# One program for the q/k projections and the pooling branch of a decoder block

**Trace summary.** The page is one execution under the profiler, slowest core; times in us unless marked ns, Lnnn a source line. Parts: engine busy times, 40 slices in busy tenths (PEclk is TensorE's granted clock), DMA queues, the critical chain, the costliest instruction groups (busy, mean ns, idle before and its releaser), DMA issues. The chain is left out here.

```text
span 3455.7 us, 53818 instructions
## 1 busy us (share of the span) xinstructions
PE 2967.0 (86%) x14990; PEld 2462.9 (71%) x14991; DVE 1694.4 (49%) x3021; ACT 1399.4 (40%) x2168; POOL 1007.8 (29%) x1244
## 2 busy tenths in 40 slices
PE   7897859997996599845867999999999999999980
PEld 6785639886784467634656888888888778888870
DVE  3200347764771344535634555555556555555536
ACT  2121126664330344421104555555555555555532
POOL 1000000000121011215742444444445445444434
PEclk9998979985998799957988999999999999999995
DMA  3343143443663321232437888888888888888855
GB/s 130 102 161 144 49 183 117 158 152 100 202 197 119 104 70 68 85 124 75 129 81 270 227 252 221 255 253 238 247 255 277 237 270 235 236 240 243 234 105 213
DMA packets 197843, 609.59 MB, mean 176 GB/s; under 512 B 35001, under 2 KB 67258, under 8 KB 168050
## 3 DMA queue, kind: packets, MB, share of 16 engines
q1 hardware_dynamic: 134482, 382.02, 31.7%
q0 software_dynamic: 55312, 186.49, 22.5%
q10 hardware_dynamic: 7952, 39.85, 2.9%
HBM read 437.88 MB, written 170.39 MB: 176 GB/s over the span
## 5 line engine op out<-in xcount | busy, mean ns | idle before, releaser
L101 PE MATMUL exp_gu<-exp_gu_hi,exp_xt_hi 128*128 x1280 | 516.1, 403 | 7.0 <-DVE exp_gu_lo L2244 5.4
L103 PE MATMUL exp_gu<-exp_gu_hi,exp_xt_lo 128*128 x1280 | 503.1, 393 | 0.0
L102 PE MATMUL exp_gu<-exp_gu_lo,exp_xt_hi 128*128 x1280 | 500.7, 391 | 0.0
L2244 DVE TENSOR_TENSOR exp_gu_lo<-exp_raw_gu,exp_gu_hi (+1 forms) x128 | 293.6, 2295 | 167.9 <-ACT exp_gu_hi L2182 167.9
L2310 POOL TENSOR_TENSOR exp_gate_tile<-exp_gate_tile 128x1 f32<-128x1 f32 x160 | 88.4, 552 | 775.1 <-DMA acc<-exp_out,exp_put_rows 553.8
L2311 POOL DMA_INDIRECT acc<-exp_out,exp_put_rows x160 | 272.1, 1700 | 32.0 <-issue 25.1
L101 PEld LDWEIGHTS exp_gu<-exp_gu_hi,exp_xt_hi 128*128 128x128 f32 x1280 | 243.4, 190 | 52.3 <-issue 7.6
L103 PEld LDWEIGHTS exp_gu<-exp_gu_hi,exp_xt_lo 128*128 128x128 f32 x1280 | 241.3, 188 | 52.3
L101 PE MATMUL exp_y<-exp_dn_hi,exp_ht_hi 128*128 x640 | 265.2, 414 | 15.5 <-ACT exp_out L2206 10.9
L102 PEld LDWEIGHTS exp_gu<-exp_gu_lo,exp_xt_hi 128*128 128x128 f32 x1280 | 242.5, 189 | 45.4
L2254 DVE TENSOR_TENSOR exp_xt_lo<-exp_tp,exp_xt_hi 128x1024 fp32r<-128x1024 f32 x161 | 197.2, 1225 | 119.1 <-ACT exp_xt_hi L2193 118.8
(11 more groups left out here) (333 smaller groups left out, 6373.7 us busy)
## 6 DMA issues: line engine op xcount, KB each, us to landing
exp_raw_gu<-in_exp_gate SPq DMA_DIRECT2D x64, 1024.0 KB, 5.5
exp_raw_gu<-in_exp_up SPq DMA_DIRECT2D x64, 1024.0 KB, 8.6
exp_raw_dn<-in_exp_down SPq DMA_DIRECT2D x64, 1024.0 KB, 11.6
qt<-qk_out ACTq DMA_DIRECT2D x12, 1024.0 KB, 6.0
kt<-qk_out ACTq DMA_DIRECT2D x12, 1024.0 KB, 6.0
attn_q_t<-qt SPq DMA_DIRECT2D x12, 1024.0 KB, 6.2
attn_k_t<-kt SPq DMA_DIRECT2D x12, 1024.0 KB, 8.4
attn_v_t<-v SPq DMA_DIRECT2D x12, 1024.0 KB, 10.4
```

The costliest lines, as they stand in the source:

```text
L101: pe.matmul(out, a_hi, b_hi, start=first, stop=False)
L102: pe.matmul(out, a_hi, b_lo, start=False, stop=False)
L103: return pe.matmul(out, a_lo, b_hi, start=False, stop=last)
L2244: dve.tensor_tensor(by_chunk(gu_lo, s, part), raw_chunk(s, part), f32(by_chunk(gu_hi, s, part)), ALU.subtract).then_inc(gu_cut, 1)
```

**Timings so far.**

- time, median of 3 (lowest to highest): 3456.03 us (3448.41 to 3460.87)
- profiled execution, its time and span: 3457.28 us, 3455.7 us
- TensorE matmul busy over the span: 2967.0 us (86%)
- VectorE, ScalarE busy over the span: 1694.4 us (49%), 1399.4 us (40%)
- q/k stage, first matmul to last: 136.0 to 312.0 us
- pooling stage, first matmul to last: 335.4 to 475.1 us
- first load of the attention stage: 486.8 us
- store of a q or k copy (1024 KB), issue to landing, median: 6.0 us

**Computes.**

```python
def hybrid_mixer(h, w_in, pool_w, pool_scale, w_out):
    B, T, _ = h.shape                      # T = 2048, D = 1024
    proj = h @ w_in
    q, k, v, p = jnp.split(proj, [ATTN_WIDTH, 2 * ATTN_WIDTH, 3 * ATTN_WIDTH], axis=-1)   # 512 columns each
    heads = lambda a: a.reshape(B, T, ATTN_HEADS, HEAD_DIM)
    attn = dilated_attention(heads(q), heads(k), heads(v)).reshape(B, T, ATTN_WIDTH).astype(h.dtype)
    pool = multiscale_pool(p, pool_w, pool_scale)
    return jnp.concatenate([attn, pool], axis=-1) @ w_out

def multiscale_pool(p, pool_w, pool_scale):
    ...
    for g, w in enumerate(POOL_WINDOWS):   # 2, 4, 8, 16, one window per group of 128 channels
        upper = cs0[:, 1:, g]
        lower = jnp.pad(cs0[:, :T + 1 - w, g], ((0, 0), (w - 1, 0), (0, 0)))
        count = jnp.minimum(pos + 1.0, float(w))[None, :, None]
        outs.append((upper - lower) / count - grp[:, :, g])
    pooled = jnp.stack(outs, axis=2)
    mixed = jnp.einsum('btgc,gcd->btgd', pooled, pool_w.astype(jnp.float32))
    return (mixed.reshape(B, T, POOL_WIDTH) * pool_scale.astype(jnp.float32)).astype(p.dtype)
```

**Patch.** The two stages become one, `stage_project`, with one barrier behind it. For each of the four groups TensorE computes the pooling projection into half 0 of PSUM, q of a head pair into half 1, k of the pair into half 0, and then the group's linear map into half 1. The loop of the q/k stage is written out. The three copies of q or k and the high and low parts of the pooled output share one buffer `out` of three slots (before, there were two sets of three slots, and two buffers for the output), so each waits for the store of what its slot held. Loads and splits of weights follow the order of the twelve projections, two buffers as before.

```diff
-def stage_project_qk(nc, xt_hi, xt_lo, w_in, qt_dram, kt_dram):
...
-def stage_pool(nc, xt_hi, xt_lo, w_in, pool_w, pool_scale, mix_hi_dram, mix_lo_dram):
...
+def stage_project(nc, xt_hi, xt_lo, w_in, pool_w, pool_scale, qt_dram, kt_dram, mix_hi_dram, mix_lo_dram):
+    groups = len(POOL_WINDOWS)
+    nb = len(PATTERNS)
+    assert groups == PAIRS
+    columns = [base + g * P for g in range(groups) for base in (3 * AW, 0, AW)]
+    with Stage(nc, "proj") as st:
...
+        out = st.sb("out", [P, nb, T], F32R)
+        acc = st.ps("acc", [P, 2, NG, GRP])
...
+        def flat(slot):
+            return acc[:, slot, :, :].rearrange("p a n -> p (a n)")
+        def stores(g, part):
+            return 48 * g + 16 * part
+        with nc.Block() as block:
+            @block.sync
+            def _(sp):
+                for c, col in enumerate(columns):
+                    if c >= 2:
+                        sp.wait_ge(split, 2 * (c - 1))
+                    sp.dma_start(w_raw[:, c % 2, :, :], w_in[:, col:col + P].rearrange("(k p) n -> p k n", p=P))\
+                        .then_inc(w_loaded[c % 2], 16)
+                    if c == 0:
+                        sp.dma_start(pw[:, :, :], pool_w.rearrange("g c d -> c g d")).then_inc(small_loaded, 16)
+                        sp.dma_start(sc[:, :], pool_scale).then_inc(small_loaded, 16)
...
+            @block.vector
+            def _(dve):
+                s = Steps(dve, step)
+                def split_weights(c):
+                    if c >= len(columns):
+                        return
+                    dve.wait_ge(w_loaded[c % 2], 16 * (c // 2 + 1))
+                    if c >= 2:
+                        dve.wait_ge(acc_ready, c - 1)
+                    dve.tensor_copy(w_hi[:, c % 2, :, :], w_raw[:, c % 2, :, :]).then_inc(split, 1)
+                    dve.wait_ge(split, 2 * c + 1)
+                    dve.tensor_tensor(w_lo[:, c % 2, :, :], w_raw[:, c % 2, :, :], f32(w_hi[:, c % 2, :, :]),
+                                      ALU.subtract).then_inc(split, 1)
+                def trailing_mean(g, w):
+                    dve.wait_ge(tok_ready, g + 1)
+                    if g >= 1:
+                        dve.wait_ge(mixed, g)
...
+                split_weights(0)
+                split_weights(1)
+                dve.wait_ge(padded, 4)
+                s.then(dve.tensor_copy(first_inv[:, :], first_n[:, :]))
+                s.then(dve.reciprocal(first_inv[:, :], first_inv[:, :]))
+                for g, w in enumerate(POOL_WINDOWS):
+                    split_weights(3 * g + 2)
+                    trailing_mean(g, w)
+                    split_weights(3 * g + 3)
+                    split_weights(3 * g + 4)
+                    dve.wait_ge(hi_ready, g + 1)
+                    dve.wait_ge(stored[1], stores(g, 2))
+                    dve.scalar_tensor_tensor(out=out[:, 1, :], in0=flat(1), scalar=sc[:, g:g + 1], in1=f32(out[:, 0, :]),
+                                             op0=ALU.mult, op1=ALU.subtract).then_inc(lo_ready, 1)
+            @block.tensor
+            def _(pe):
+                def project(c, slot):
+                    pe.wait_ge(split, 2 * c + 2)
+                    for k in range(KC):
+                        for n in range(NG):
+                            cols = slice(n * GRP, (n + 1) * GRP)
+                            last = product(pe, acc[:, slot, n, :], w_hi[:, c % 2, k, :], w_lo[:, c % 2, k, :],
+                                           xt_hi[:, k, cols], xt_lo[:, k, cols], k == 0, k == KC - 1)
+                    last.then_inc(acc_ready, 1)
+                for g in range(groups):
+                    if g:
+                        pe.wait_ge(qk_ready, 2 * g)
+                    project(3 * g, 0)
+                    if g:
+                        pe.wait_ge(lo_ready, g)
+                    project(3 * g + 1, 1)
+                    pe.wait_ge(tok_ready, g + 1)
+                    project(3 * g + 2, 0)
+                    pe.wait_ge(qk_ready, 2 * g + 1)
+                    pe.wait_ge(small_loaded, 32)
+                    pe.wait_ge(pooled, g + 1)
+                    src = [sum_a, sum_b][(g + 1) % 2]
+                    for n in range(NG):
+                        last = pe.matmul(acc[:, 1, n, :], pw[:, g, :],
+                                         src[:, PADW + n * GRP:PADW + (n + 1) * GRP], start=True, stop=True)
+                    last.then_inc(mixed, 1)
+            @block.scalar
+            def _(act):
+                def keep(g, part, slot, scale, dram):
+                    act.wait_ge(acc_ready, 3 * g + 2 + part)
+                    for b, (_, dil) in enumerate(PATTERNS):
+                        if g or part:
+                            act.wait_ge(stored[b], stores(g, part) if b < 2 else 32 * g + 16 * part)
+                        if b < 2 and g and part == 0:
+                            act.wait_ge(lo_ready, g)
+                        last = act.activation(f32(out[:, b, :]).rearrange("p (n r i) -> p n r i", r=dil, i=P),
+                                              flat(slot).rearrange("p (n i r) -> p n r i", r=dil, i=P),
+                                              ACT.Copy, scale=scale)
+                    last.then_inc(qk_ready, 1)
+                    act.wait_ge(qk_ready, 2 * g + part + 1)
+                    for b in range(nb):
+                        act.dma_start(dram[b][g, :, :], f32(out[:, b, :])).then_inc(stored[b], 16)
+                act.wait_ge(padded, 4)
+                for g in range(groups):
+                    act.wait_ge(acc_ready, 3 * g + 1)
+                    if g:
+                        act.wait_ge(pooled, g)
+                        act.wait_ge(mixed, g)
+                    act.activation(tok[:, PADW:], flat(0), ACT.Copy).then_inc(tok_ready, 1)
+                    keep(g, 0, 1, -(HD ** -0.5), qt_dram)
+                    keep(g, 1, 0, 1.0, kt_dram)
+                    act.wait_ge(small_loaded, 32)
+                    act.wait_ge(mixed, g + 1)
+                    act.wait_ge(stored[0], stores(g, 2))
+                    act.activation(out[:, 0, :], flat(1), ACT.Copy, scale=sc[:, g:g + 1]).then_inc(hi_ready, 1)
+                    act.wait_ge(lo_ready, g + 1)
+                    act.dma_start(mix_hi_dram[g, :, :], f32(out[:, 0, :])).then_inc(stored[0], 16)
+                    act.dma_start(mix_lo_dram[g, :, :], f32(out[:, 1, :])).then_inc(stored[1], 16)
+                act.wait_ge(stored[0], stores(groups, 0))
+                act.wait_ge(stored[1], stores(groups, 0))
+                act.wait_ge(stored[2], 32 * groups)
...
-            stage_project_qk(nc, xt_hi, xt_lo, w_in, qt, kt)
-            stage_pool(nc, xt_hi, xt_lo, w_in, pool_w, pool_scale, mix_hi, mix_lo)
+            stage_project(nc, xt_hi, xt_lo, w_in, pool_w, pool_scale, qt, kt, mix_hi, mix_lo)
```

More of the change, by code:

```diff
@@ L348, in stage_pool @@
-def stage_pool(nc, xt_hi, xt_lo, w_in, pool_w, pool_scale, mix_hi_dram, mix_lo_dram):
+def stage_project(nc, xt_hi, xt_lo, w_in, pool_w, pool_scale, qt_dram, kt_dram, mix_hi_dram, mix_lo_dram):
     groups = len(POOL_WINDOWS)
-    with Stage(nc, "pool") as st:
+    nb = len(PATTERNS)
+    assert groups == PAIRS
+    columns = [base + g * P for g in range(groups) for base in (3 * AW, 0, AW)]
+    with Stage(nc, "proj") as st:
         w_raw = st.sb("w_raw", [P, 2, KC, P])
@@ L362, in stage_pool @@
         first_inv = st.sb("first_inv", [P, PADW])
-        out_hi = st.sb("out_hi", [P, T], F32R)
-        out_lo = st.sb("out_lo", [P, T], F32R)
+        out = st.sb("out", [P, nb, T], F32R)
         acc = st.ps("acc", [P, 2, NG, GRP])
[L366 to L369, removed]
+        w_loaded = [st.sem("w_loaded0"), st.sem("w_loaded1")]
+        stored = [st.sem(f"stored{n}") for n in range(nb)]
+        small_loaded, split, acc_ready, tok_ready = (st.sem(n) for n in ("small_loaded", "split", "acc_ready", "tok_ready"))
+        qk_ready, pooled, mixed, hi_ready, lo_ready = (st.sem(n) for n in (
+            "qk_ready", "pooled", "mixed", "hi_ready", "lo_ready"))
+        padded, step = st.sem("padded"), st.sem("step")
+        def flat(slot):
+            return acc[:, slot, :, :].rearrange("p a n -> p (a n)")
+        def stores(g, part):
+            return 48 * g + 16 * part
         with nc.Block() as block:
@@ L394, in _ @@
                 s = Steps(dve, step)
[L395 to L406, removed]
-                                      ALU.subtract).then_inc(split, 1)
[L409 to L421, removed]
+                def split_weights(c):
[7 more added lines that the diff above has]
+                    dve.tensor_tensor(w_lo[:, c % 2, :, :], w_raw[:, c % 2, :, :], f32(w_hi[:, c % 2, :, :]),
+                                      ALU.subtract).then_inc(split, 1)
+                def trailing_mean(g, w):
                     dve.wait_ge(tok_ready, g + 1)
@@ L439, in _ @@
                                       ALU.subtract).then_inc(pooled, 1)
```

(46 more changed lines are left out.)

**Effect.** The edit saved 1.1% of the run time.

| | before | changed |
|---|---|---|
| median (lowest to highest), 4 runs each | 3453.79 us (3448.41 to 3460.87) | 3418.43 us (3414.47 to 3420.92) |
| profiled execution, time and span | 3457.28, 3455.7 us | 3414.47, 3412.9 us |
| first load of the attention stage | 486.8 us | 440.3 us |
| first matmul of the projections to that load | 350.8 us | 304.5 us |
| that load to the end of the span | 2968.9 us | 2972.6 us |

The ratio is 0.9893, 95% interval 0.9861 to 0.9924: about 35 us less by the medians of this measurement, 26 to 48 us by the interval. In the trace the attention stage starts 46.5 us earlier, and all that follows takes 3.7 us longer.

A forecast was written before the change was run, and what follows sets the result against it. The prediction took TensorE to bound both stages, run one after the other up to 487 us. About 60 us gross less 15.5 us added gave about 45 us net: 3412 us, range 3401 to 3425.

The forecast's parts named there:

- a mean is hidden: Pooling stage: q and k behind each pooling product, about 44 us of matmuls, outlast the tok copy and the trailing mean.
- 51.8 us of idle time: TensorE around the pooling stage: waits of 23.4 us before it, 9.1 us for output low parts, 19.3 us for the last mean, removed.
- 8.7 us of slow clock: TensorE after pauses: three restarts at clock 0.50 cost about 6 us; the last linear map took 6.27 us instead of 3.60.
- 6 us of pauses: At three joints the next pooling product waits for k's copies, 5.42 us against 3.60 us of linear map: about 2 us each.
- 9.5 us of longer tail: Stage end: the last output waits for k's copies, their issue (1.8 us) and a landing (6.0 us), adding about 9.5 us.
- 3418 us for the case that each pause costs 2 us: TensorE at the three joints: if the clock falls after the short pauses too, the kernel takes about 3418 us.
- a whole pooling product at half clock behind each pause: After each joint, 96 matmuls at 0.43 instead of 0.229 us, about 19 us three times: 3469 us, no gain.
- one block of fixed length: Everything behind the projections starts from a barrier and should move as one block.

**Why the forecast held, and which of its terms were off.**

**The main cause.** The kernel is faster because TensorE no longer stands still for 51.8 us around the pooling branch: 23.4 us between the last product of k and the first of the pooling stage, 9.1 us in two waits for the low part of the output, 19.3 us ahead of the last linear map. With the order of before kept and both stages put into one program, without the barrier and the second stage's start, the projections took 324.5 us from their first matmul to the attention stage's first load, against 350.8 us before: 26.4 us. With the order changed as well they took 304.5 us: another 20.0 us. The whole is 46.4 us; and cutting the changed program into two stages in the middle made the projections 27.4 us longer.

**Why the order counts.** The forecast was that a mean is hidden once q and k stand behind each pooling product. The trace shows it: the longest mean, of window 16, ends at 389 us, and TensorE is busy with q and k until 418 us. Where the four groups follow one another, the last has no product left to hide behind, and the 19.4 us before its map stay, as the run without the barrier but in the old order shows.

**The sum, term by term.** Forecast were 51.8 us of idle time and 8.7 us of slow clock (6 for three restarts, 2.7 for the last map) removed, 6 us of pauses and 9.5 us of longer tail added: 45 us. Measured from the first matmul to the attention stage: 51.8 us of waits removed; the stretch from the first matmul to the end of the last map, without its idle times, fell from 287.4 us (339.2 - 51.8) to 279.9 us (286.1 - 6.2), that is 7.5 us; three pauses of 2.07 us, 6.2 us added; the tail grew from 11.7 to 18.3 us, 6.7 us with the decimals. 51.8 + 7.5 - 6.2 - 6.7 = 46.4 us. The 7.5 us are, within 0.2 us, the slow clock, read from the distances between the starts of matmuls. The three restarts had cost 7.2 us, a little more than forecast, in stretches of 4 to 6 us, and the last map 2.7 us; of that 1.7 us came back behind one of the new pauses and 0.6 us at the stage's start.

**The term furthest off is the tail: 9.5 us forecast, 6.7 measured.** The tail is the stretch from the last linear map to the next stage's first load. Its growth was put together from the rest of k's copies, 1.8 us to issue their three stores and 6.0 us for a landing, the median over all such stores. In the trace issue and landing overlap. The output's high part needs only the buffer slot of the first of the three stores, and began 4.1 us after the first issue began. The low part needs the slot of the second; it began 0.5 us after the high part was done, where the kernel before had a gap of 0.03 us. With 2.0 us of copies that makes 6.6 of the 6.7 us. The Trainium skill, "DMA: Bandwidth & Descriptors", section "Two DMAs through the same engine are not ordered", says that within one queue of one DMA engine the descriptors start in order though they are pipelined; the trace agrees as far as it goes, with 4.1 us for the first of three stores against a median of 6.1 us for the three.

**The clock behind the pauses was left open, and it went both ways.** The forecast counted no loss there and gave 3418 us for the case that each pause costs 2 us. In both traces of the changed kernel one of three pauses did, and cost 1.7 us: in the first, 12 matmuls ran in 4.2 us at a granted clock of 0.59, where 19 ran behind another pause. So it is chance that the measured median, 3418.43 us, is this second figure: two of its three losses did not occur, and the same kernel measured again took 3412.60 us. The Trainium skill, "TensorE: Matmul & The Clock Gate", section "Wait — 56ns, not 53.3ns?", gives 426.7 and 215.7 ns from start to start of 512-column matmuls at 1.2 and 2.4 GHz. The trace agrees at the lower level (10 matmuls in 4.3 us at 0.50, in the kernel before) and is slower at the upper one (768 matmuls in 176 us at 0.99, 0.229 us each). The way in which the change could have failed, a whole pooling product at half clock behind each pause (3469 us), did not occur: even behind the second pause the clock was back to 1.00 within 4.3 us.

**Why the medians differ by 35 us where the stage gained 46.** The forecast took all that follows as one block of fixed length. It is the same work (13294 matmuls in both traces), and the windows from the attention stage's first load to the end show nothing that belongs to the change; first the kernel before, then the changed one:

```profile
487.00:3455.00 2968.00, 2574.23 (x13294) 2145.75 (x13294) 1584.86 (x2935) 1309.21 (x2101) 989.99 (x1218) 0.92 0.62 187
```

```profile
440.40:3412.00 2971.60, 2573.88 (x13294) 2142.68 (x13294) 1584.94 (x2935) 1309.80 (x2101) 995.18 (x1218) 0.92 0.62 187
```

TensorE's busy time and the clock agree, and the 3.6 us more lie between its instructions. The changed kernel traced again took 2967.8 us there, less than the kernel before, and its median was 42.7 us under that of the kernel before. Beside it the kernel before ran between 3425.65 and 3467.09 us in 18 runs, and its time went with TensorE's mean granted clock, 0.932 in the shortest run and 0.916 in the longest. The two differences of medians, 35.4 and 42.7 us, are draws from such a scatter; both intervals (0.9861 to 0.9924, and 0.9854 to 0.9922) hold the stage's 46.4 us and the forecast's 45.

**What to carry to other kernels.**

Between two stages that keep the same engine busy, read the time from the last matmul of one to the first of the next, the seam: here it was 23.4 us of idle time, 26.4 us were gained without that seam, and a seam put back elsewhere cost 27.4 us. Then ask which independent products could stand behind one whose result goes through a long chain on other engines; two of them, 44 us, covered a chain on ScalarE and VectorE of up to 14 us for each group (375.1 to 389.0 us in the last). Price a wait for a buffer by the store of that very slot, not by the median of a burst.

**What was not expected of the hardware.**

A pause of 2.07 us, of the same length each time, sometimes halves the granted clock and sometimes does not: in one trace of the changed kernel only the second of three did (0.59 over the next 4.2 us), in the other only the third (0.59, with 11 matmuls in 4.2 us). And the clock can stay at half for long while TensorE does not pause. In the attention stage of the kernel before, TensorE was busy for 40.00 of 40 us in both of these stretches:

```profile
526.80:566.80 40.00, 40.00 (x364) 35.91 (x363) 27.75 (x106) 24.79 (x90) 0.00 (x0) 1.00 0.13 43
766.80:806.80 40.00, 40.00 (x219) 36.38 (x219) 19.27 (x110) 20.78 (x91) 0.00 (x0) 0.50 0.11 35
```

In the first the clock is 1.00, with 364 matmuls; in the second it is 0.50, with 219 (of a somewhat different mix). TensorE had stood still for 1.44 us up to 748.6 us; the clock fell some 2 us later, to 0.50, and did not rise again before the stage's last matmuls, near 838 us. Behind an earlier pause in that stage, of 1.70 us, it had stayed at 1.00. The other four traces show the same: a pause of 1.8 to 2.1 us without a fall, then one of 2.1 to 2.7 us and more than 70 us at half clock without a further pause. The runs here do not tell the cause.
